# Eight experts cast ahead in place of eleven, and a new order of the first expert loads, in a hybrid decoder layer

## The diff under test

`PC` has 8 experts in place of 11, and their casts stand in other slots. Only expert 0 is asked for in the slots of the mixing. Experts 1 and 2 are asked for when the last normalised tile is computed; before, expert 2 and the gate and up weights of 3 waited for all stores of `h2`. The four gather buffers are zeroed earlier, the first four gathers are issued ahead of the loads for expert 3 and of the overflow weights, and the clearing of `wov` stands behind them. VectorE builds the second one-hot matrix with one fused instruction per column, in place of a compare, a wait and a product over four columns.

```diff
-PC = [4, 6, 8, 10, 12, 14, 17, 19, 22, 25, 28]
+PC = [4, 6, 9, 12, 15, 18, 22, 26]
...
-        cast_slot = {5: [4], 9: [6], 13: [8], 16: [10], 18: [12], 20: [14], 22: [17], 24: [19], 26: [22], 28: [25], 30: [28]}
+        cast_slot = {6: [4], 11: [6], 16: [9], 19: [12], 22: [15], 25: [18], 28: [22], 31: [26]}
...
-                    dve.tensor_tensor(OHm, bi(iota[:, 0:NB], NB), bg(qf[:, lo:lo + 4], NB), ALU.is_equal).then_inc(*nxt())
-                    dve.wait_ge(*after())
-                    dve.tensor_tensor(OHq[z], OHm, bg(tokv[:, lo:lo + 4], NB), ALU.mult).then_inc(*d_oh.do(g))
-                    dve.wait_ge(*d_oh.at(g))
+                    for j in range(4):
+                        ins = dve.tensor_scalar(OHq[z][:, j, :], iota[:, 0:NB], qf[:, lo + j:lo + j + 1], tokv[:, lo + j:lo + j + 1], ALU.is_equal, ALU.mult)
+                    ins.then_inc(*d_oh.do(g))
...
+                        for i in range(4):
+                            pool.memset(Gb[i].rearrange("p h d -> p (h d)").bitcast(F32), 0.0).then_inc(*e_zero.do(i))
                     load_gu(k)
                     load_d(k)
...
-                    if 0 <= s - 36 < 2:
+                    if 0 <= s - 36 < 1:
                         first_experts(s - 36)
...
-                pool.wait_ge(*h2S[0].at(7)); pool.wait_ge(*h2S[1].at(7))
-                load_gu(2); load_d(2); load_gu(3)
-                for E in LATE:
-                    cast_expert(E)
+
+                pool.wait_ge(*t_hb.at(31))
+                load_gu(1); load_d(1); load_gu(2); load_d(2)
+                pool.wait_ge(*e_zero.at(3))
+                pool.wait_ge(*d_idx.at(0))
                 for i in range(4):
-                    pool.memset(Gb[i].rearrange("p h d -> p (h d)").bitcast(F32), 0.0).then_inc(*e_zero.do(i))
-                pool.wait_ge(*d_s.at(0))
+                    gather(i)
+                load_gu(3)
                 pool.memset(wov.bitcast(F32), 0.0).then_inc(*e_zero.do(4))
                 pool.wait_ge(*e_zero.at(4))
-                pool.wait_ge(*d_idx.at(0))
-                gather(0)
-                gather(1)
-                gather(2)
                 pool.wait_ge(*d_ov.at(0))
                 load_ov(0)
                 for s in range(NS):
-                    if s + 3 < NS:
+                    if s > 0 and s + 3 < NS:
                         gather(s + 3)
```

More of the change, by code:

```diff
@@ L283, in build @@
         OHq = [Z(4 * NB).rearrange("p (j n) -> p j n", j=4) for _ in range(2)]
-        OHm = Z(4 * NB).rearrange("p (j n) -> p j n", j=4)
         p1T = Z(NB); inv = Z(NB)
@@ L1933 @@
 C_DER, C_MASK0, C_WLX, C_SIN, C_COS, C_NSIN, C_KD, C_MASK1, C_WRT, C_WOUT, C_STATE = 8, 27, 16, 34, 40, 41, 45, 46, 54, 62, 63
-D_GEX, D_P1, D_LAST = 8, 32, 80
+D_GEX, D_P1, D_LAST = 8, 32, 72
 def make_in_maps(inp):
```

## The program it belongs to

```python
h = rmsnorm(x, g_mix[i]); proj = h @ w_in[i]
# q, k, v -> sliding-window attention; lx, lg -> conv, RG-LRU, GeLU gate
mix = jnp.concatenate([rmsnorm(attn, g_attn_out[i]), rmsnorm(lru, g_lru_out[i])], axis=-1)
x = x + mix @ w_out[i]
h2 = rmsnorm(x, g_ffn[i])
x = x + hierarchical_moe(h2, ...)       # 4 groups x 8 experts, top-1 group, top-2 experts in it
...
gate = jax.nn.sigmoid(rmsnorm(x, g_ple[i]) @ w_ple_gate[i])
x = x + gate * (p[i] @ w_ple_proj[i])
return rmsnorm(x, g_final)
# one expert, on its tokens:
hid = jax.nn.silu(t @ w_gate) * (t @ w_up) * combine
out = out + hid @ w_down                # w_gate, w_up: 1024x512, w_down: 512x1024
```

## Baseline

| what | value |
|---|---|
| median of 3 runs | 1423.6 us (1420.78 to 1425.73) |
| the profiled execution, its own time | 1426.66 us |
| its span on the slowest core (7) | 1425.1 us |
| TensorE / VectorE / ScalarE / GpSimd busy | 76% / 50% / 48% / 41% of the span |
| chain that ended last | TensorE 37%, DMA 22%, VectorE 17%, issue 11%, ScalarE 6% |
| bytes moved by DMA | 244.99 MB |

### One profiled run, no edit

How to read it: one execution, slowest core, us unless ns; L and a number is a source line. 1 busy time by engine, 2 the same in 40 slices (tenths; PEclk the granted TensorE clock), 3 DMA queues, 4 the chain that set the end, 5 groups by cost and what they waited for, 6 DMA issues and landing times.

```text
span 1425.1 us, 26009 instructions; the slowest of 8 cores (1398.0 to 1425.1 us)
## 1 busy us (share of the span) xinstructions
PE 1079.5 (76%) x7882; PEld 706.9 (50%) x7882; DVE 716.3 (50%) x1244; ACT 677.9 (48%) x1105; POOL 589.3 (41%) x714
## 2 busy tenths in 40 slices
PE   2445567778888887336989999989997998484874
PEld 1122224444555554225767776767765776261331
DVE  2687777869988876255212222212221221024996
ACT  3766668868877762000423333323332333123763
POOL 6576664435442213032344454534442444012443
PEclk9766688889999979655999999999998999797997
DMA  9988899997767626972799999989999899947642
GB/s 180 186 125 138 143 144 132 128 163 136 112 129 140 148 60 156 199 133 52 171 210 230 228 218 196 213 200 215 217 211 229 187 209 194 198 163 285 217 164 119
DMA packets 72374, 244.99 MB, mean 172 GB/s; under 512 B 23719, under 2 KB 30631, under 8 KB 53680
## 3 DMA queue, kind: packets, MB, share of 16 engines
q0 software_dynamic: 46288, 135.65, 57.8%
q1 hardware_dynamic: 25952, 107.67, 23.3%
HBM read 426.49 MB, written 104.86 MB: 373 GB/s over the span
## 4 chain that ended last, share of the span: by engine, by line
PE 37%; DMA 22%; DVE 17%; issue 11%; ACT 6%; POOL 4%; another core or an unknown queue 1%; DVEq 1%; ACTq 0%; POOLq 0%; SPq 0%
PE ps L766 15%; PE ps L783 8%; DMA sb_R<-h2scr,sb_R 8%; DMA sb_R<-wall,sb_R 5%; DMA h2scr<-sb_R 3%; DVE sb_R L1173 3%; PE ps L484 2%; PE ps L744 2%; DMA sb_R<-w_in 2%; DMA sb_R<-xin 2%; DVE sb_R L1269 2%; POOL sb_R L1713 2%; PE ps L648 1%; DMA sb_R<-ident 1%
## 5 line engine op out<-in xcount | busy, mean ns | idle before, releaser
L766 PE MATMUL ps<-sb_R 128*128 128x256 bf16 x3008 | 350.0, 275 | 15.5 <-DMA sb_R<-wall,sb_R 14.1
L766 PEld LDWEIGHTS ps<-sb_R 128*128 128x128 bf16 x3008 | 295.2, 98 | 69.7 <-issue 17.1
L1874 POOL DMA_INDIRECT yscr<-sb_R x94 | 94.9, 1009 | 325.4 <-DVE sb_R L1627 307.7
L1619 DVE TENSOR_TENSOR sb_R<-sb_R,ps 128x512 bf16<-128x512 f32 x94 | 64.7, 688 | 299.2 <-PE ps L766 299.2
L783 PE MATMUL ps<-sb_R 128*128 128x512 bf16 x752 | 184.0, 388 | 1.3 <-DVE sb_R L1619 1.2
L1627 DVE COPY sb_R<-ps 128x512 f32<-128x512 f32 x94 | 65.1, 692 | 191.4 <-PE ps L783 191.4
L1066 ACT ACTIVATE sb_R<-ps 128x512 f32<-128x512 f32 x94 | 56.3, 599 | 207.2 <-PE ps L766 207.2
L1060 ACT COPY sb_R<-ps 128x1024 bf16<-128x1024 bf16 x94 | 91.0, 1016 | 120.0 <-PE ps L744 120.0
L1701 POOL TENSOR_SCALAR sb_R<-sb_R 128x1 f32<-128x1 f32 x96 | 31.8, 331 | 252.2 <-ACT sb_R L861 94.1
L1859 POOL DMA_INDIRECT sb_R<-h2scr,sb_R x94 | 97.7, 1039 | 53.0 <-DVE sb_R L1600 27.6
L484 PE MATMUL ps<-sb_R 128*128 128x512 bf16 x256 | 92.7, 527 | 30.3 <-DVE sb_R L1181 15.5
(11 more groups left out here) (251 smaller groups left out, 2048.1 us busy)
## 6 DMA issues: line engine op xcount, KB each, us to landing
sb_R<-wall POOLq DMA_DIRECT2D x63, 1024.0 KB, 19.5
wbf<-wall POOLq DMA_DIRECT2D x33, 1024.0 KB, 27.2
sb_R<-wbf SPq DMA_DIRECT2D x33, 1024.0 KB, 14.9
sb_R<-xin SPq DMA_DIRECT2D x48, 512.0 KB, 12.1
sb_R<-yscr SPq DMA_DIRECT2D x16, 1024.0 KB, 6.3
xscr<-sb_R SPq DMA_DIRECT2D x16, 512.0 KB, 10.4
sb_R<-xscr SPq DMA_DIRECT2D x16, 512.0 KB, 7.9
out<-sb_R SPq DMA_DIRECT2D x16, 512.0 KB, 2.7
```

The costliest lines, as they stand in the source:

```text
L766: ins = pe.matmul(bank(b)[:, q * 256:(q + 1) * 256], lhsT=w_[:, c, f * P:(f + 1) * P], rhs=hTs[s % 2][:, c, :], start=(c == 0), stop=(c == 7))
L1619: dve.tensor_tensor(hid[s % 2][:, fp * 2:fp * 2 + 2, :], sgs[fp].rearrange("p (q t) -> p q t", q=2), bank(3 + 2 * fp).rearrange("p (q t) - ...
L1874: pool.indirect_dma_start(y_d, bass.IndirectOffsetOnAxis(ap=didx[:, blk:blk + 1], axis=0), Yb[k % NY], None, bounds_check=breg(2 * T_OWN - ...
```

## On the chip

Run time stayed within half a per cent, up by 0.46%.

The kernel became slower: 1432.01 us against 1425.96 us (medians of 20 runs each), a ratio of 1.0046 with a 95% interval of 1.0023 to 1.0068. The profiled execution has a span of 1430.6 us on its slowest core (0); spans go from 1400.8 to 1430.6 us, before from 1398.0 to 1425.1 us.

A forecast was written before the change was run, and what follows sets the result against it. DMA was taken to decide all three stretches that matter. 1423.6 - 10 - 22 + 8 - 3 + 25 gave about 1422 us, taken down to 1416 us for transfers beginning earlier; range 1393 to 1442 us.

The forecast's parts named there:

- Three experts over the casting queue cost 28 us of DMA: Expert stage: three more experts arrive by casting queue, 19.1 us against 9.7 each on the plain queue, 28 us in all.
- The expert stage becomes 25 us longer, not 40: Expert stage: 28 us for three experts plus 12 us for expert 3's later transfers, counted as 25 us for DMA slack.
- The mixing gains 10 us from fewer casts: Mixing: two casts fewer stand before the 28.48 us wait for an input load, gaining about 10 us.
- One expert in place of two in the last slots gains 22 us: End of mixing: the store of normalised tokens waits 10 to 17 us instead of 36.12, gaining about 22 us.
- 8 us are given back: Last token tile: loads of two experts meet the last stores, which the dispatch awaits, costing 8 us.
- The shorter one-hot code gains 3 us: Dispatch: the shorter one-hot code, bound partly by TensorE, gains about 3 us.
- An earlier start of the expert stage lets its transfers begin earlier: Expert stage: its transfers begin earlier, so 1416 us is taken as likeliest in place of about 1422 us.
- The strongest way it saw to end slower: Expert stage fully DMA-bound pays all 40 us, last stores wait another 15 us: about 1443 us; slower in all 0.35.

## Review

### Why the prediction was wrong

The prediction expected 1416 us against 1423.6 us and chose the wrong side; the kernel became slower by 0.46% (1.0046, interval 1.0023 to 1.0068). It had both directions right, a gain ahead of the expert stage and a loss in it, and failed in the sizes: the loss in the stage came out at 31.8 us in place of 25, the gain ahead of it at 21.6 us in place of 27, and 6 us more had been taken off with no figure behind them.

**The main cause.** Three more experts arrive as float32 and are converted on their way on chip, in the expert stage, whose DMA share was already 0.94 (660 to 1260 us, mean of the cores), in place of being converted during the mixing, whose share was 0.83. With eleven casts put back into the changed kernel, and nothing else, the expert stage (first gather to last scatter, mean of the cores) fell from 647.0 to 618.4 us and the kernel took 0.9947 of the time before; with the eight casts alone put into the kernel before, the stage grew from 615.2 to 640.0 us, the time of its DMA packets (over 16 engines) from 568.6 to 596.7 us, and the kernel took 1.0127. With three of the experts read from bfloat16 copies through the same queue, with as many packets and written bytes in it, the stage was 621.1 us. So the price is that of the converting transfers, some 25 to 29 us of stage for three experts, and neither the number of transfers in the queue nor the new order of the loads. TensorE meets it as longer waits for gathered tokens (33.8 to 52.4 us in the mean of the cores) and for overflow weights (21.4 to 25.8 us), which come through that queue. Whether the conversion or the double bytes read make these transfers dear stays open.

Point by point (a figure that sets a kernel with half of the change against the kernel before or the changed one comes from two measurements, and may be off by a few us):

- *Three experts over the casting queue cost 28 us of DMA.* Right in mechanism and size: with the eight casts alone the stage's DMA time grew by 28.1 us (568.6 to 596.7). The stage itself grew by 24.8 us, and it shrank by 28.6 us when the eleven casts were put back into the changed kernel.
- *The expert stage becomes 25 us longer, not 40 (28 us for the three experts and 12 us for the later loads of expert 3), since DMA has some slack.* This step failed: the discount of 15 us was nearly twice too large. The stage became 31.8 us longer. The slack was read from one window of one core, with a DMA share of 0.88 from 1060 to 1120 us; that window shows 1.01 after. (The prediction's text has 0.99 to 1.02 for the stage; its own windows read 0.99, 0.88 and 1.03.) Some slack there was, for in the changed kernel the stage's DMA time grew by 46.4 us (568.6 to 615.0) and the stage by less. But the three experts used little of it: their 28 us showed almost in full. The rest showed in part: on top of the eight casts the new order lengthens the stage by 647.0 - 640.0 = 7.0 us, with eleven casts by 3.2 us.
- *The mixing gains 10 us from fewer casts.* Nearly right: the last `h2` store is issued 8.1 us earlier with the eight casts alone, and 5.9 us when eight and eleven are compared under the new order. The wait for an input load that it was priced from, about 30 us, did go away, but shorter waits came later in the mixing, as at 415.65 us.
- *One expert in place of two in the last slots gains 22 us, and 8 us are given back when the next two experts meet the last stores.* The 22 us were oversized. The wait for the `h2` store did shrink, from 35.5 to 20.1 us in the mean of the cores, which is 15.4 us. The last store, though, was issued 9.7 us earlier with the new order and eleven casts, and 7.5 us earlier when the new order is added to eight casts. The shorter wait was priced from the queue's mean: six transfers at 38 us. In the trace the six were asked for at 552.5 us and the last store behind them landed at 599.1 us, 46.6 us later; the three of the changed kernel were asked for at 545.6 us and the last store behind them landed at 573.7 us, 28.2 us later. That is 8 to 9 us a transfer in a stretch that also has stores and input loads. The 8 us were given back for loads that would meet the last stores; they do not meet. The loads of experts 1 and 2 start only at 594.92 us, 0.47 us after the last of the stores was issued, which landed in 2.04 us (2.17 us on the core profiled before). The stretch from the last group of stores to the first gather became shorter, from 63.0 to 57.0 us. SyncE's timeline has the last group of stores, GpSimd's the loads (start us, us, engine line, what):

```profile
585.72 9.06 SPq L374 DMA_DIRECT2D h2scr<-sb_R  x3
```

```profile
594.92 1.14 POOL L1801 DMA_DIRECT2D sb_R<-wall  x2 [6.98 <-DVE sb_R L1330]
```

- *The shorter one-hot code gains 3 us.* It gained 0.9 us: from the first one-hot instruction to the first gather it is 21.0 us before and 20.1 us after. Another 3.5 us came from what the prediction passed over, the clearing of the overflow weights that no longer runs beside the dispatch (last section).
- *An earlier start of the expert stage lets its transfers begin earlier, hence 1416 in place of the sum's 1422 us.* No row stood behind these 6 us. The stage did begin 21.6 us earlier, and that was already in the sum; the stage then took longer.

The sum that the traces give for the mean of the cores: 15.6 us earlier at the last store, 6.0 us in the dispatch, 31.8 us lost in the expert stage, 1.2 us won after it: 9.0 us longer, where the mean span grew by 8.9 us. The prediction's own sum had 27 us ahead of the stage and 25 us in it: each was off by 5 to 7 us, both in the direction of faster, and with the 6 us that no row supported that was enough to turn the sign. The strongest way it saw to end slower had all 40 us in the stage and a wait of 15 us for the last stores: the 31.8 us lie between its 40 and the 25, and the last stores did not wait. It comes to the 1443 us named only if the 15 us stand in place of the 8.

### What to carry to other kernels

Work that is moved into a stage with a DMA share of 0.94 should be charged nearly in full there, however few bytes the change saves in all: here 28 us of DMA time for three experts cost 25 to 29 us of stage, taking them out of the mixing won only 6 to 8 us, and the kernel was slower with 9.44 MB fewer moved. A change of two halves is best summed, and tried, as two: the new order with the old eleven casts took 0.9947 of the time, and the fewer casts that came with it took that away. A DMA share below 1, in one window of one core above all, is no reserve that a sum may count on.

### What the hardware showed that was not expected

A VectorE instruction on 128x32 elements stood still while GpSimd cleared a buffer. The timeline of GpSimd in the kernel before (start us, us, engine line, what):

```profile
632.47 5.22 POOL L1884 MEMSET sb_R<- 128x6144 f32 x1 [11.15 <-PE ps L722]
```

VectorE's timeline in the same kernel:

```profile
634.07 3.65 DVE L1558 TENSOR_SCALAR sb_R<-sb_R 128x32 f32<-128x32 f32 x1
637.82 0.19 DVE L1560 TENSOR_TENSOR sb_R<-sb_R 128x32 f32<-128x32 f32 x1
```

and VectorE's in the changed kernel, where the clearing comes behind the gathers:

```profile
616.60 0.18 DVE L1557 TENSOR_SCALAR sb_R<-sb_R 128x32 f32<-128x32 f32 x1
616.89 0.19 DVE L1559 TENSOR_TENSOR sb_R<-sb_R 128x32 f32<-128x32 f32 x1
```

The clearing ends at 637.69 us, the waiting instruction at 637.72 us; without it the same instruction takes 0.18 us. The instructions just before it in that time, a `tensor_tensor` and a scan among them, were not held up. The 3.65 us stand on all eight cores of both kernels that clear the buffer at this place (the kernel before, and with eight casts), and on no core of the four kernels that clear it behind the gathers. The place of the clearing was not tried alone; the other parts of the new order moved with it. The Trainium skill, "SBUF — State Buffer", section "Who interferes with whom", states that a VectorE `tensor_scalar` in a two-port mode and a GpSimd instruction exclude each other for the whole of the one that came first; the 3.65 us here agree. In which mode the instruction ran, the trace does not show.

The same 9.44 MB of copies made a shorter expert stage through the GpSimd queue, which already had more to carry, than through SyncE (621.1 against 625.8 us, and 0.9903 against 0.9956 of the time). The stages of the single cores overlap (616.3 to 624.3 and 614.6 to 632.6 us), but the intervals of the two ratios do not (0.9869 to 0.9936 and 0.9941 to 0.9971). The DMA time of the stage is the same, 579.2 us; TensorE waited 27.6 us for overflow weights with SyncE and 21.3 us with GpSimd, in the mean of the cores. Why stays open.
